# Odd attention: the mask joins the scores on TensorE, and maxima and exponentials read the banks

**Profile.** One profiled execution on the slowest core, in us unless ns is written; L12 is line 12 of the kernel. 1 busy time (PEld: TensorE's weight loads), 2 busy tenths in 40 slices (PEclk: granted clock), 3 DMA queues, 4 the chain that ended last, 5 costly groups with the idle time before them and its releaser, 6 DMA issues. The chain is left out here.

```text
span 2641.4 us, 44330 instructions
## 1 busy us (share of the span) xinstructions
PE 2431.8 (92%) x16488; PEld 2160.9 (82%) x16488; DVE 1854.0 (70%) x3808; ACT 1319.5 (50%) x2022; POOL 574.5 (22%) x392
## 2 busy tenths in 40 slices
PE   5698999998999999778999999999999987888998
PEld 4488999997888887557999998888887866877877
DVE  6787888868777776775888865766666666654754
ACT  3345665556454545354665456545555535044643
POOL 0001666664000000200566666200000020000000
PEclk9799999999999999889999999999999998999999
DMA  8754777791777775724677774477674542042554
GB/s 348 279 165 149 181 183 181 182 260 56 247 264 262 266 265 192 275 80 144 171 182 182 182 183 123 135 216 216 218 218 155 175 140 80 4 129 95 174 167 153
DMA packets 200513, 480.52 MB, mean 182 GB/s; under 512 B 54448, under 2 KB 87728, under 8 KB 199760
## 3 DMA queue, kind: packets, MB, share of 16 engines
q1 hardware_dynamic: 150960, 431.75, 51.3%
q10 hardware_dynamic: 12576, 47.29, 4.8%
q0 software_dynamic: 36864, 0.15, 3.5%
HBM read 461.15 MB, written 17.96 MB: 181 GB/s over the span
## 5 line engine op out<-in xcount | busy, mean ns | idle before, releaser
L283 DVE TENSOR_TENSOR weight_low<-weight_raw,weight_high 128x1024 fp32r<-128x1024 f32 x732 | 893.6, 1223 | 375.2 <-ACT weight_high L277 365.1
L277 ACT ACTIVATE weight_high<-weight_raw 128x1024 fp32r<-128x1024 f32 x732 | 774.1, 1059 | 646.1 <-DMA weight_raw<-peer_v_dram 342.0
L387 PE MATMUL bank<-h_parts,weight_high 128*128 128x256 f32 x4608 | 842.7, 286 | 38.1 <-DVE h_parts L570 21.7
L387 PEld LDWEIGHTS bank<-h_parts,weight_high 128*128 128x128 f32 x4608 | 729.6, 195 | 40.3 <-issue 40.3
L387 PE MATMUL bank<-h_parts,weight_low 128*128 128x256 f32 x2304 | 657.8, 286 | 0.0
L1217 POOL DMA_INDIRECT gate_table<-pick_expo,pick_spot x256 | 475.3, 1857 | 594.4 <-DVE pick_expo L1319 379.9
L387 PEld LDWEIGHTS bank<-h_parts,weight_low 128*128 128x128 f32 x2304 | 448.6, 195 | 0.0
L394 PE MATMUL bank<-h_parts,weight_high 128*128 128x512 f32 x1120 | 400.5, 407 | 39.1 <-DVE weight_low L283 17.5
L1505 PE MATMUL bank<-weight_high,act_high 128*128 128x512 f32 x1024 | 316.0, 390 | 7.2 <-DVE act_low L1572 6.1
L1505 PE MATMUL bank<-weight_low,act_high 128*128 128x512 f32 x1024 | 315.3, 389 | 0.0
L1505 PE MATMUL bank<-weight_high,act_low 128*128 128x512 f32 x1024 | 315.2, 389 | 0.0
(11 more groups left out here) (350 smaller groups left out, 2594.3 us busy)
## 6 DMA issues: line engine op xcount, KB each, us to landing
weight_raw<-peer_u_dram SPq DMA_DIRECT2D x256, 512.0 KB
weight_raw<-peer_v_dram SPq DMA_DIRECT2D x256, 512.0 KB
kept<-ada_later_dram ACTq DMA_DIRECT2D x54, 512.0 KB
gate_table<-kept ACTq DMA_DIRECT2D x8, 2048.0 KB, 17.4
weight_raw<-peer_w_q_dram SPq DMA_DIRECT2D x32, 512.0 KB
kept<-gate_table SPq DMA_DIRECT2D x256, 64.0 KB, 3.4
weight_raw<-w_in_dram SPq DMA_DIRECT2D x32, 512.0 KB
weight_raw<-mlp_w_up_dram SPq DMA_DIRECT2D x32, 512.0 KB
```

Of the source, the lines that this page charges most:

```text
L277: self.nc.scalar.activation(self.high[:, slot, :], self.raw[:, slot, :], ACT.Identity) \
L283: eng.tensor_tensor(self.low[:, slot, :], self.raw[:, slot, :], self.high[:, slot, :].bitcast(F32), ALU.subtract) \
L387: mm = self.nc.tensor.matmul(out, w, x, start=(start and i == 0), stop=(stop and i == 2), skip_group_check=skip)
```

**Starting point.**

| what | value |
|---|---|
| median of the timed runs | 2637.85 us |
| span of the profiled execution | 2641.4 us |
| TensorE busy (PE) | 2431.8 us, 92% |
| VectorE busy (DVE) | 1854.0 us, 70% |
| ScalarE busy (ACT) | 1319.5 us, 50% |
| first score product starts at | 1107.41 us |
| transposes of two following heads start at | 1128.22 and 1132.32 us |

**Reference program.**

```python
for i in range(S // Q_BLOCK):                      # Q_BLOCK = 128, S = 256
    kv_len = (i + 1) * Q_BLOCK
    q_i = q[:, i * Q_BLOCK:kv_len]
    s = jnp.einsum('bqhmd,bkhmd->bhmqk', q_i, k[:, :kv_len]).astype(jnp.float32) * scale   # scale = 0.125
    q_pos = i * Q_BLOCK + jnp.arange(Q_BLOCK)
    mask = jnp.arange(kv_len)[None, :] <= q_pos[:, None]
    s = jnp.where(mask, s, -jnp.inf)
    pr = jax.nn.softmax(s, axis=-1)
    a = pr[:, :, 0] - lam * pr[:, :, 1]
    outs.append(jnp.einsum('bhqk,bkhd->bqhd', a.astype(v.dtype), v[:, :kv_len]))
o = jnp.concatenate(outs, axis=1).astype(jnp.float32)
o = o * lax.rsqrt(jnp.mean(o * o, axis=-1, keepdims=True) + EPS) * g_sub * (1.0 - lam_init)
```

**Patch.** The mask and the unit matrix are each copied once, by ScalarE, into a rounded fp32 type (fp32r) in the block ahead. For each half of a head TensorE first writes the product of unit matrix and mask, 384 columns over all 128 rows, into the bank, and the score products accumulate on top of it. VectorE's two scale-and-add passes go; its maxima read the banks, and the factor 0.125 moves into the step that negates the maxima. ScalarE's exponentials read the banks, with the factor as their scale, and write the SBUF buffer. The wait of TensorE for the scores of two heads before is now for their exponentials; the wait for the weighing of two heads before moves from VectorE to ScalarE.

```diff
+    rounding = core.hidden_parts.rearrange("p n s t -> p (n s t)")
+    mask_round, eye_round = rounding[:, 12000:12000 + 384], rounding[:, 12384:12384 + P]
...
             core.prepare_root()
+            nc.scalar.activation(mask_round, mask, ACT.Identity)
+            nc.scalar.activation(eye_round, core.c("ident"), ACT.Identity)
             act.wait_ge(lam_summed.sem, lam_summed.at(1))
...
             def scores(h):
                 if h >= 2:
-                    pe.wait_ge(scored_taken.sem, scored_taken.at(h - 1))
+                    pe.wait_ge(exped.sem, exped.at(h - 1))
                 for m in range(2):
                     half = slice(64 * m, 64 * m + 64)
+                    nc.tensor.matmul(core.bank[2 * (h % 2) + m][:, 0:384], eye_round, mask_round, start=True, stop=False,
+                                     skip_group_check=True)
                     for i in range(2):
                         mm = nc.tensor.matmul(core.bank[2 * (h % 2) + m][:, span[i]], turned[half, h, i * P:(i + 1) * P],
-                                              turned[half, 8 + h, 0:(i + 1) * P], start=True, stop=True)
+                                              turned[half, 8 + h, 0:(i + 1) * P], start=False, stop=True, skip_group_check=True)
...
             def peaks(h):
                 dve.wait_ge(scored.sem, scored.at(h + 1))
-                if h >= 2:
-
-                    dve.wait_ge(weighed.sem, weighed.at(h - 1))
-                s = probs[:, h % 2]
-                for m in range(2):
-                    i = nc.vector.scalar_tensor_tensor(out=s[:, m], in0=core.bank[2 * (h % 2) + m][:, 0:384], scalar=0.125,
-                                                       in1=mask, op0=ALU.mult, op1=ALU.add)
-                i.then_inc(scored_taken.sem, 1)
-                dve.wait_ge(scored_taken.sem, scored_taken.at(h + 1))
+                s = core.banks[:, 2 * BANK * (h % 2):2 * BANK * (h % 2) + 2 * BANK].rearrange("p (m k) -> p m k", m=2)
                 mine = peak[:, 4 * (h % 2):4 * (h % 2) + 4]
                 nc.vector.tensor_reduce(mine[:, 0:2], s[:, :, 0:P], AX_X, ALU.max)
                 link(nc.vector.tensor_reduce(mine[:, 2:4], s[:, :, P:3 * P], AX_X, ALU.max))
-                nc.vector.tensor_scalar(mine, mine, -1.0, None, ALU.mult).then_inc(peaked.sem, 1)
+                nc.vector.tensor_scalar(mine, mine, -0.125, None, ALU.mult).then_inc(peaked.sem, 1)
...
             def exponentials(h):
                 act.wait_ge(peaked.sem, peaked.at(h + 1))
+                if h >= 2:
+                    act.wait_ge(weighed.sem, weighed.at(h - 1))
...
-                        j = nc.scalar.activation(part[:, m, span[i]], part[:, m, span[i]], ACT.Exp, bias=minus_peak(h, m, i),
-                                                 accum_out=sums(h, m, i))
+                        j = nc.scalar.activation(part[:, m, span[i]], core.bank[2 * (h % 2) + m][:, span[i]], ACT.Exp,
+                                                 bias=minus_peak(h, m, i), scale=0.125, accum_out=sums(h, m, i))
```

More of the change, by code:

```diff
@@ L1839, in odd_mixer @@
         "heads_scored", "heads_peaked", "heads_exped", "heads_weighed", "heads_flipped", "flips_kept", "heads_mixed"))
-    scored_taken, mixed_taken = sig("scores_taken"), sig("mixed_taken")
+    mixed_taken = sig("mixed_taken")
     squared, summed, logged = sig("squared"), sig("square_sums"), sig("logged")
@@ L1978, in odd_mixer @@
     step.close(step.used)
-    for s in (scored, peaked, exped, weighed, flipped, kept, mixed, scored_taken, mixed_taken, squared, summed, logged):
+    for s in (scored, peaked, exped, weighed, flipped, kept, mixed, mixed_taken, squared, summed, logged):
         s.close(HEADS)
```

**Forecast.** TensorE's in-order chain was to bound each head: 3.66 us plus 0.35 for mask products gives 4.0, or 4.4 with overlap lost. Taking 4.25 added 1 us over seven intervals, and early half-clock heads some 0.5: 2639 us, between 2632 and 2646.

**Outcome.** New time over old: 1.006, so slower.

The changed kernel takes 2655.42 us (median of 8 runs, 2648.8 to 2660.25), the kernel before 2639.94 us (8 runs, 2632.2 to 2645.57): a ratio of 1.006, with a 95% interval of 1.0045 to 1.0075. It is slower by about 15.5 us.

What follows compares the result with a forecast made beforehand.

Steps and rivals of the forecast that it cites:

- No change that can be measured, 2639 us, at 4.25 us a head: Whole kernel: attention heads go from 4.10 to 4.25 us, total 2639 us; chance 0.92 of staying within 0.3%.
- a point between 4.0 and 4.4 us a head: Attention head time taken as 4.25 us, between 4.0 with the mask products added and 4.4 with overlap also lost.
- TensorE's chain: TensorE's in-order work per attention head: 3.66 us of 4.10 without its wait for VectorE, 4.0 with the mask products.
- A mask product between the halves could end their overlap, for some 0.4 us a head: Attention scores: a mask product over all rows between the halves could end their overlap, some 0.4 us more a head.
- Two mask products cost 0.35 us a head at full clock: Attention head on TensorE: two mask products, 768 columns together, add about 0.35 us at full clock.
- VectorE's release can bring 0.7 us a head at the most: Attention head: two passes off VectorE, 1.02 us, save at most 0.7 us a head, 5 us over seven intervals.
- The strongest way to the slower side: Attention block: overlap lost, half clock through all heads, 1.6 us more each, 13 us in all, 2651 us; slower given 0.05.

**Why the prediction was wrong.**

The main cause of the 15.5 us: the score products of a head's two halves sit on different rows of TensorE's array, 0 to 63 and 64 to 127, and ran side by side; the change put a mask product over all 128 rows between them. With both mask products moved ahead of the scores, and nothing else changed, the kernel took 2638.5 us, 0.9995 of the kernel before. With a 32-column product over all rows between the halves of the old kernel, and no other change, it took 2659.8 us, 1.0078.

What that does has two parts. First the overlap: the score products of one half, standing alone, take 0.85 us at full clock and 1.58 us at half clock, as long as both halves together where nothing stands between them (0.87 us with both mask products first, 1.59 us in the kernel before). The Trainium skill, TensorEngine Tiling (Array Packing), Key Properties, says that tiles of the array run in parallel and that a change of tiling mode drains TensorE. The traces agree with the first: two records of 0.58 us, one of each half, take 0.59 us together in the kernel before. The second fits that mask and scores of a half take 1.20 us at full clock with half-row score products and 0.83 us with full-row ones, although two score records of 256 columns take 1.06 us at half clock in either form.

Second the clock: with the halves apart the block ran at a granted clock of 0.50, 1.2 GHz, from its start until past the last scores, though TensorE was busy in 7.42 of each 8 us. The rest of a head's chain on TensorE slowed down with it. Four heads in a row took 8.00 us each in place of 4.10. Begun at full clock, the changed kernel fell to half some 3 us into the block and still took 2657.6 us, 1.0063 of the kernel before. With its order kept but the score products on all 128 rows it took 2641.4 us, 1.0005. So the low clock came neither from the slow start nor from the order alone. Whether it is the half of the rows, or the time lost at each change of rows, that held it down stays open.

How much each part costs is an estimate. With the mask products first, a head takes 3.93 us at full clock. Standing apart, mask and score products of a half take 1.20 us at full clock, 2.41 us for both halves, where with the masks first they take 1.50; that gives about 4.84 us a head without overlap at full clock, against 4.10 before. The other 3.16 us of the 8.00 are the clock's. The old kernel with the small product between the halves bears this out: its heads came 7.63 us apart at half clock and 4.76 us apart once the clock was up.

Point by point:

- *No change that can be measured, 2639 us, at 4.25 us a head.* Wrong. The step that failed was the one that took a point between 4.0 and 4.4 us a head: it priced TensorE's chain at full clock in all but the first heads. The chain is what bound, as forecast, but without the overlap and at half clock it is 8.00 us.
- *A mask product between the halves could end their overlap, for some 0.4 us a head.* The mechanism was right and read from the right row. The size was off: 0.9 us at full clock (2.41 against 1.50 us). The price was under half of the 0.93 us that both halves took together, but each half alone takes about as long as the two.
- *Two mask products cost 0.35 us a head at full clock.* Right: 0.34 us, from 3.93 us with them and 3.59 us without.
- *VectorE's release can bring 0.7 us a head at the most.* It held as a bound: with the mask left out a head took 3.59 us, 0.5 us less, and the kernel 0.9986 of the time before (0.9971 to 1.0001), no gain clear of noise.
- *The strongest way to the slower side: overlap lost and half clock through all heads, 1.6 us a head, 2651 us.* This is what happened, and it was given a chance of 0.05. No working stands behind its 1.6 us; measured, a head took 3.9 us longer, since transposes, mix and sums of squares run at half clock too and the mask and score products take 4.58 us there. The old trace bore a hint: the block began at half clock and came up only after 13 us, so full clock was not to be taken for granted there.

ScalarE's exponentials from the banks were slightly shorter than from SBUF (0.47 against 0.49 us for 256 columns), and VectorE's maxima took the same 0.42 and 0.68 us. Neither mattered.

**What to carry to other kernels.**

Where products on different row groups of TensorE run side by side, nothing over all rows belongs between them: issue the full-row products first, or after the whole group. When work moves onto TensorE, price its chain at both levels of the clock, and ask whether the new order leaves half of the array without work: here the clock came up with the halves side by side and with all rows at work, and with the halves apart only in one traced execution. A stretch that in the old trace only just comes up to full clock may lose it by a change in order alone.

**What the runs showed of the hardware that was not expected.**

- TensorE at work without a gap neither brought its clock up nor kept it. In the changed kernel its records follow one another without a gap from 1107.37 to 1121.40 us, and the granted clock stayed at 0.50. Seven full-row products ahead of the block brought it in at full clock; then half-row products, one half after the other with mask products between, ran without a gap and the clock fell from full to half some 3 us on. The Trainium skill, TensorE: Matmul & The Clock Gate, What's actually happening, says that activity releases the throttle; being busy in these rows was not enough here, so the measurement narrows that sentence.
- With halves apart the clock can come up all the same: it rose after about 30 us (1107.85 to 1137.45) in one execution of the old kernel with the halves split. What decides that is open.
- What half-row products lose, they lose at the change to and from full-row ones. Two fp32 score records of 256 columns take 1.06 us at half clock on 64 rows and on 128. But a mask product and the scores of one half take 1.20 us at full clock and 2.19 us at half clock with half-row scores, and 0.83 and 1.60 us with full-row scores. By that a change of rows costs an estimated 0.2 us at full clock and 0.3 us at half clock, with two changes in each half. The Trainium skill, TensorE: Matmul & The Clock Gate, in its closing table's entry on small contractions, says that a product on fewer rows takes the same time; the records of the score products agree.
